# Moving thirty expert-row sums from VectorE to TensorE inside a delta-rule stage

**Profile.** One profiled execution on the slowest core, in us unless ns is written; L12 is line 12 of the kernel. 1 busy time (PEld: TensorE's weight loads), 2 busy tenths in 40 slices (PEclk: granted clock), 3 DMA queues, 4 the chain that ended last, 5 costly groups with the idle time before them and its releaser, 6 DMA issues. The chain is left out here.

```text
span 2105.7 us, 20076 instructions
## 1 busy us (share of the span) xinstructions
PE 1630.1 (77%) x6227; PEld 1004.9 (48%) x6227; DVE 1274.8 (61%) x2916; ACT 611.2 (29%) x1673; POOL 653.4 (31%) x526
## 2 busy tenths in 40 slices
PE   7968856898588986869458779867778756887877
PEld 6668734677255543757235557523333222332332
DVE  4246744126699547899587566977666544555553
ACT  2122232112255423233447413322323211111111
POOL 0000000002133324344144334433444264545551
PEclk9959985599799998989778889989999989999998
DMA  4200000235799978576578799879999799999996
GB/s 160 85 1 1 1 31 0 70 135 224 295 395 389 394 277 331 223 297 256 213 275 327 277 377 394 343 328 422 421 421 417 328 413 421 420 420 420 421 421 282
DMA packets 88213, 596.31 MB, mean 283 GB/s; under 512 B 11269, under 2 KB 14469, under 8 KB 16953
## 3 DMA queue, kind: packets, MB, share of 16 engines
q0 software_dynamic: 73728, 536.90, 63.2%
q1 hardware_dynamic: 13240, 57.46, 7.5%
q10 hardware_dynamic: 1152, 0.81, 0.1%
HBM read 593.04 MB, written 2.10 MB: 283 GB/s over the span
## 5 line engine op out<-in xcount | busy, mean ns | idle before, releaser
L200 POOL DMA_INDIRECT ring<-in_expert_uv,idx x352 | 451.8, 1284 | 1210.9 <-DVE gates L1441 503.8
L291 PE MATMUL acc<-ring,diag 128*128 128x512 f32 x1120 | 550.8, 641 | 122.6 <-ACT diag L274 114.9
L243 DVE CUSTOM_DVE_ANT_0 ring<-ring,y 128x1024 f32<-128x1024 f32 x352 | 419.9, 1222 | 120.6 <-DMA ring<-in_expert_uv,idx 118.9
L291 PEld LDWEIGHTS acc<-ring,diag 128*128 128x128 f32 x1120 | 220.5, 204 | 405.7 <-issue 403.8
L1697 PE MATMUL acc<-big_ring,big_diag 128*128 128x512 f32 x640 | 313.9, 649 | 101.9 <-ACT big_diag L1684 101.8
L1661 DVE CUSTOM_DVE_ANT_0 big_ring<-big_ring,y 128x1024 f32<-128x1024 f32 x160 | 195.7, 1226 | 184.2 <-DMA big_ring<-in_expert_uv,stage 184.2
L1697 PEld LDWEIGHTS acc<-big_ring,big_diag 128*128 128x128 f32 x640 | 129.2, 207 | 286.5 <-issue 152.9
L1642 POOL DMA_INDIRECT big_ring<-in_expert_uv,stage x160 | 198.5, 1241 | 177.1 <-PE acc L1697 144.6
L265 ACT ACTIVATE acts<-dots 128x2 f32<-128x2 f32 x176 | 35.6, 202 | 394.7 <-DVE dots L243 332.1
L1495 PE MATMUL key_banks<-xnT,w_blocks 128*128 128x256 f32 x512 | 119.4, 388 | 1.6 <-DVE xnT L1540 1.6
L1495 PEld LDWEIGHTS key_banks<-xnT,w_blocks 128*128 128x128 f32 x512 | 98.2, 196 | 18.4 <-issue 3.3
(11 more groups left out here) (310 smaller groups left out, 1942.4 us busy)
## 6 DMA issues: line engine op xcount, KB each, us to landing
w_blocks<-in_w_in SPq DMA_DIRECT2D x18, 1024.0 KB, 8.5
w_blocks<-in_w_pq SPq DMA_DIRECT2D x16, 1024.0 KB, 5.7
w_blocks<-in_w_out SPq DMA_DIRECT2D x8, 1024.0 KB, 6.9
ring<-in_expert_uv,idx POOLq DMA_INDIRECT x352, 9.9
big_ring<-in_expert_uv,stage POOLq DMA_INDIRECT x160, 27.3
h<-in_x SPq DMA_DIRECT2D x4, 512.0 KB, 6.4
keysT<-in_keysT SPq DMA_DIRECT2D x2, 1024.0 KB, 4.8
out<-h SPq DMA_DIRECT2D x4, 512.0 KB, 3.8
```

The source lines that it names most:

```text
L200: pool.indirect_dma_start(self.ring[:, k, :], None, self.uv, row).then_inc(self.full[k], 16)
L243: dve.tensor_tensor_reduce(out=self.ring[:, k, 0:D], in0=self.ring[:, k, 0:D], in1=self.xn[:, tt, :], scale=1.0, scalar=0.0, op0=ALU.mult, ...
L291: mm = pe.matmul(self.acc[:, a * 512:(a + 1) * 512], self.diag[:, m % DRING, :], self.ring[:, k, D + a * 512:D + (a + 1) * 512], start=ins ...
```

**Old kernel.**

| what | value |
|---|---|
| median of three runs | 2112.36 us |
| profiled execution | 2107.64 us, span 2105.7 us |
| TensorE (PE) busy | 1630.1 us (77%) |
| VectorE (DVE) busy | 1274.8 us (61%) |
| ScalarE (ACT) busy | 611.2 us (29%) |
| DMA over the span | 283 GB/s mean |
| mean granted TensorE clock | 0.877 |
| VectorE's row sums (line 220) | 72, 1283 ns each |

**Computes.**

```python
def block(args):
    xb, eb, gb = args
    h = jnp.einsum('ped,pd->pe', expert_u[eb], xb)
    return jnp.einsum('pe,ped->pd', jax.nn.gelu(h, approximate=False) * gb, expert_v[eb])
```

```python
a_mat = m + jnp.eye(CHUNK, dtype=f32)
sol = lax.linalg.triangular_solve(a_mat, rhs, left_side=True, lower=True, unit_diagonal=True)
def step(S, inp):
    v_new = u_c - jnp.einsum('bhcd,bhde->bhce', w_c, S)
    o = jnp.einsum('bhcd,bhde->bhce', qg_c, S) + jnp.einsum('bhij,bhje->bhie', qk_c, v_new)
    S = S * gl_c[..., None, None] + jnp.einsum('bhcd,bhce->bhde', kd_c, v_new)
    return S, o
```

**Modification.** The first row that VectorE may sum is moved behind the delta rule's 62 rows. Of these, 30 rows (15 pairs) were VectorE's; TensorE now sums them, and ScalarE makes 30 more diagonal matrices. 42 rows stay with VectorE, and every other pair from attention's first row on is its own.

```diff
         self.summed, self.due, self.sums = whole.sem("summed"), [0, 0], 0
-        first = SHARE["score_own"] + SHARE["project"]
-        last = first + SHARE["delta_rule"] + SHARE["attention"] + SHARE["out_project"]
+        first = SHARE["score_own"] + SHARE["project"] + SHARE["delta_rule"]
+        last = first + SHARE["attention"] + SHARE["out_project"]
         last += SHARE["score_and_choose"] * 3 // 5
         self.by_dve = [first <= i < last and (i - first) // PAIR % 2 == 1 for i in range(total)]
```

**Outcome.** The kernel needs nearly the same time, 0.48% more.

The kernel after took 2121.72 us (median of five runs, 2118.75 to 2123.32) against 2112.36 us before, a ratio of 1.0048 with a 95% interval of 1.003 to 1.0065: slower by about 10 us. The forecast was 2115 us, with "no measurable change" as its likeliest outcome. Later sections compare kernels with medians of 2110.44 and 2110.73 us for the kernel before, in the runs made beside them. The profiled execution took 2118.79 us, with a span of 2116.9 us.

The account below looks back on a forecast made before the run. It took both engines as full in the solve's levels and VectorE as the limit outside: about 16 us lost, plus 1 to 2 us for opening the accumulator, against about 15 us gained, gave 2115 us, range 2105 to 2124.

Parts of the forecast that it names:

- no measurable change: Whole kernel: forecast 2115 us, within 0.3% of the time before, chance 0.51.
- VectorE full in the levels: Triangular solve's levels: VectorE was taken as full beside TensorE, with 2.67 us of it for its own pair of rows.
- About 16 us lost in the levels, and 1 to 2 us for opening the accumulator: Delta rule's solve: six couples of levels lose 2.7 us each; TensorE waits for VectorE's addition at the second token tile.
- About 15 us gained outside the levels: Delta rule outside the solve's levels: nine moved pairs free VectorE, for a gain of about 15 us.
- there VectorE is the limit: Outside the levels: between 920 and 940 us VectorE is busy 19.65 us of 20, TensorE 5.00.
- The four pairs ahead of the levels: Before each tile's first level: two pairs give back 2.6 us each, 10.3 us in all, their matmuls fitting TensorE's wait.
- The two pairs beside the state update: Delta rule's state update: 3 us gained together, since TensorE stands in that chain too.
- The two pairs in the normalisation: Delta rule's normalisation: about 1 to 2 us gained, given as an estimate.
- The ninth pair, in attention's start: Attention's start: VectorE waits 9.4 us for a transfer there, so the pair gives nothing.
- The route to a faster kernel: Rows fill TensorE's idle stretches, clock stays high, nine pairs gain 23 us against 16: 2105 us; faster by over 0.3%: 0.17.

**Why the prediction was right about the place and short of the size.**

**The main cause: TensorE was already full in the levels of the triangular solve.** The triangular solve of the delta rule runs in levels, and six of the fifteen moved pairs of rows fell into them. The forecast said that two levels would go from 15.02 to 17.74 us because each needs 5.44 us of matmuls and a pair of rows 3.43 us more on TensorE. Before, TensorE was busy 14.52 of 15.10 us there. The trace of the kernel after has 17.70 us, with TensorE busy for all of them and VectorE waiting 2.16 us in each level. With only those six pairs (12 of the 30 rows) moved the kernel was slower by 0.93%, 19.6 us; with only the other nine pairs moved it was faster by 0.52%, 11 us. With half of the matmul work of five of the six pairs left out, a level with such a pair shrank from 8.85 to 7.13 us and the time came back to that of before (ratio 1.0007). So the slowdown is TensorE's own time for those rows. It is not ScalarE's added diagonals, which were all still made with the half left out. It is not a later release of the ring's buffers, as 18 rows moved outside the levels cost nothing, though VectorE's waits for gathered rows grew from 7.5 to 12.7 us. And it is not the shift of the alternation in the later stages, which alone measured 1.0003. The forecast also called VectorE full in the levels. That reading was wrong, at no cost to the sum: VectorE was busy 12.30 of 15.10 us.

The Trainium skill, PSUM — Partial Sum Buffer, section "Engine vs sequencer instructions", says that matmuls start and complete in program order. By that rule the next level's matmuls can't pass the rows ahead of them. The trace agrees: the next level began at 975.66 us, 3.43 us after the rows began at 972.23.

**"About 16 us lost in the levels, and 1 to 2 us for opening the accumulator": the levels were right, the opening was mis-sized.** The levels lost 7.9 us in the first 128-row tile, where the forecast has about 8, and 11.8 in the second, 4.0 more. Of those 4.0 the opening explains 3.8: TensorE waited 2.04 us for VectorE's addition of the old accumulator, and the eight entries of rows then took 5.40 us in place of 3.60, at a mean granted clock of 0.77 in that stretch, part at 1.2 and part at 2.4 GHz, after TensorE had stood idle for that wait. In the kernel with half of the matmul work left out the wait was the same and they took 3.70 us at 1.00, so only the wait came every time. In all the levels and the opening cost 19.6 us against the 17 to 18 forecast. Giving the opening pair alone back to VectorE took 6.5 us off the second tile's levels and left a ratio of 1.0022.

**"About 15 us gained outside the levels": this step failed.** The stage gave back 8.1 us in the two profiles compared, and 6.5 us between the means of seven (159.3 to 162.6 us outside the levels with the nine pairs on VectorE, 153.6 to 156.3 with them on TensorE). The forecast read "there VectorE is the limit" from one window, 920 to 940 us, and carried it to the other stretches. Its parts:

- The four pairs ahead of the levels were reckoned at 2.6 us each, 10.3 in all, because TensorE had been waiting there up to 10.9 us for VectorE. Moved alone they shortened the kernel by 0.29%, 6 us, and the stage by 6.3 to 8.7 us, by which of two executions with the old stage code it is compared. Where the pairs stand, 6.8 us came off: 4.1 for the two in the second tile, 2.7 for the one directly ahead of the first tile's levels. For these three the mechanism held. The fourth pair stands ahead of the first tile's decay, and there VectorE was busy only 8.40 of 15.95 us: its wait for TensorE's matmuls grew from 1.7 to 4.0 us, which took 2.3 of the 2.67 us that the pair had freed.
- The two pairs beside the state update were reckoned at 3 us together and gave 0.4 to 0.6 (19.6 and 19.4 us became 19.3 and 19.3 with the nine pairs moved, and 19.2 and 19.2 with all fifteen). Before, TensorE was busy 18.30 us of the first tile's 19.61; with the nine pairs moved it was busy for all 19.31. VectorE lost 2.67 us of work with each pair and got waits for TensorE in its place.
- The two pairs in the normalisation were reckoned at 1 to 2 us and gave nothing: the four profiled kernels with them on TensorE took 43.3 to 44.7 us there, the four with them on VectorE 41.2 to 44.1. VectorE came to wait for matmuls with rows ahead of them. The forecast had called this an estimate and had no row for it.
- The ninth pair, in attention's start, was reckoned at nothing. No kernel moved it alone.

**Right range, wrong likeliest outcome.** 2121.7 us lies in the range of 2105 to 2124 us, but "no change", to which the most chance went, was not what happened. The forecast set 16 to 18 us of loss against 15 of gain; the stage shows 19.6 against 8.1, 11.5 us, and the whole time 10.1 (0.48%). The later stages kept their time, as forecast: 1.0003 for the shifted order alone.

**The route to a faster kernel did not come.** It was that rows would fill TensorE's idle stretches and keep its clock up, so that all nine pairs outside the levels pay. The granted clock did rise, from a mean of 0.85 between 785 and 1030 us to 0.95, but in the levels it had been 1.00 before the change already, so none of the rise helped there.

**What to carry to other kernels.**

Count what the receiving engine has to spare in one period of the loop, not its busy share over the stage: before the change TensorE was busy 179 of the 245 us from 785 to 1030 and yet had 0.6 us to spare in two levels, where a pair of rows asks 3.43. Work that VectorE does in 1.28 us a row and TensorE in 1.72 is worth moving where the giver is the one waited for and the receiver is seen idle ahead of the same dependence. Check this for each stretch and not for one window of the stage. Here four such pairs of fifteen gave a ratio of 0.9971, and all nine outside the levels 0.9948, with intervals that overlap; what cost time were the six inside the levels. Look for the one moved item that carries a handshake, such as the first row of a new accumulator: it can cost more than its neighbours together.

**What the runs showed of the hardware that was not expected.**

Where a new accumulator is opened, the same eight entries of row matmuls after the same 2.03 to 2.04 us wait took 5.40 us in two kernels (all thirty rows moved, and only the twelve in the levels) and 3.70 in a third (all moved, half of the matmul work of ten of them left out). Windows of the first and of the third show the granted clock beside it (length, busy time of PE, PEld, DVE, ACT, POOL, then granted clock, DMA share, GB/s):

```profile
997.00:1004.50 7.50, 5.46 (x12) 2.29 (x10) 6.49 (x10) 0.28 (x1) 1.37 (x1) 0.77 0.51 175
```

```profile
984.00:990.40 6.40, 4.37 (x16) 2.31 (x16) 6.14 (x10) 0.96 (x4) 1.24 (x1) 1.00 0.57 232
```

The Trainium skill, TensorE: Matmul & The Clock Gate, section "Part 1: The HAM clock gate (the "warmup" mystery)", gives two states of the clock, 1.2 and 2.4 GHz. The trace agrees: in the kernel with only the twelve rows in the levels moved, where these rows took 5.40 us, single weight loads of the rows stand side by side at 0.19 and 0.33 us, nothing between:

```profile
1004.04 0.19 PEld L296 LDWEIGHTS acc<-ring,diag 128*128 128x128 f32 x1 [0.24 <-issue]
1004.59 0.33 PEld L296 LDWEIGHTS acc<-ring,diag 128*128 128x128 f32 x1 [0.35 <-issue]
```

Why the same short wait brings the lower level in one kernel and not in another was not settled; it is worth 1.7 us here.
